# Neighbourhood offsets by DMA from a slanted copy in DRAM, in place of small products on TensorE

## The diff under test

The products, their eviction on VectorE, and the two constant matrices are gone. Eight DMAs write, head by head, a copy of the table in DRAM in which each of the seven row offsets stands 64 times in rows of 128 values; a source step of 127 values per partition then gives each partition its own shift. Sixteen DMAs per layer fetch the offsets from it into `bias`, one after each weight load from the block after `("o", 1)` on, the first behind a wait for the last solve. GpSimd adds the window mask in two instructions, and VectorE waits for them before the scores.

```diff
-    add(("uw", 2), ("scan_v", 2), ("uw", 3), ("b_bias", 0), ("b_bias", 1), ("scan_o", 2), 1, ("b_bias", 2), ("scan_v", 3), ("b_bias", 3),
-        ("scan_o", 3), ("a_sum",), ("b_bias", 4), 1, ("a_gate", 0), ("a_gate", 1), ("b_bias", 5), 1, ("a_out", 0), ("a_out", 1), 2,
-        ("b_bias", 6), ("b_bias", 7))
+    add(("uw", 2), ("scan_v", 2), ("uw", 3), ("scan_o", 2), 1, ("scan_v", 3),
+        ("scan_o", 3), ("a_sum",), 1, ("b_window",), ("a_gate", 0), ("a_gate", 1), 1, ("a_out", 0), ("a_out", 1), 2)
...
+        skew = nc.dram_tensor("skew", (NAH, 7, C, P), F32).ap()
...
                     def gatecols():
...
-                        pe.wait_ge(*room(mb[5], "rpb"))
-                        m = NAH * RPB_R
-                        mm(mb[5].t[0:RPB_C, 0:NAH * 7], rpb[0:m, :], K("pick")[0:m, :], start=True, stop=True).then_inc(mb[5].full, 1)
...
-                    def b_bias(i):
-                        b = mb[i % 2]
-                        pe.wait_ge(*released("rpb"))
-                        pe.wait_ge(*room(b, ("bias", i)))
-                        z1 = K("toeplitz")[0:RPB_C]
-                        for k in range(8):
-                            c = 8 * i + k
-                            last = mm(b.t[0:C, k * 56:(k + 1) * 56], z1[:, GRID - 1 - c:2 * GRID - 1 - c], rpbT[0:RPB_C, :], start=True, stop=True)
-                        last.then_inc(b.full, 1)
...
+                    def load_bias(i):
+
+                        t, half, slot = i // (2 * STEPS), i // STEPS % 2, i % STEPS
+                        row = (CHUNKS[0] + CHUNKS[1])[slot] - CHUNKS[t][half]
+                        if i == 0:
+                            sp.wait_ge(rpb_spread, 16 * NAH)
+                            sp.wait_ge(*filled(("w", STEPS - 1)))
+                        src = bass.AP(skew.tensor, (row + 3) * C * P + GRID - 1, [[P - 1, C], [7 * C * P, NAH], [1, C]])
+                        sp.dma_start(bias[rows_of(half), t, :, slot * C:(slot + 1) * C], src).then_inc(bias_in[t], 16)
+
+                    def spread_rpb(h):
+
+                        table = na_rpb[layer, h]
+                        first = table.offset + 4 * RPB_C + WIN - 1 - (GRID - 1)
+                        src = bass.AP(table.tensor, first, [[RPB_C, 7], [0, C], [1, P]])
+                        sp.dma_start(skew[h], src).then_inc(rpb_spread, 16)
...
                         load_unit(unit)
+                        first = block_no[("c", 3)]
+                        if unit % UN == 0 and 0 <= unit // UN - first < NAH:
+                            spread_rpb(unit // UN - first)
+                        after = unit - (UN * block_no[("o", 1)] + RAW)
+                        if 0 <= after < 2 * NT * STEPS:
+                            load_bias(after)
...
-                    def b_bias(i):
-                        if i == 0:
-                            dve.wait_ge(*filled(("w", STEPS - 1)))
-                        dve.wait_ge(*filled(("bias", i)))
-                        b = bank_of(("bias", i))
-                        src = b.t[0:C, 0:8 * 56].rearrange("p (c h o) -> p h o c", c=8, h=NAH)
-                        for t in range(NT):
-                            for half in range(2):
-                                r = CHUNKS[t][half]
-                                dst = bias[rows_of(half), t].rearrange("p h (k c) -> p h k c", k=STEPS)[:, :, :, 8 * i:8 * i + 8]
-                                win = K("window")[0:C, 8 * i:8 * i + 8][:, None, None, :].to_broadcast([C, NAH, 2, 8])
-
-                                tt(dst[:, :, 0:2], src[:, :, 3 - r:7 - r:3], win, ALU.add)
-                                last = tt(dst[:, :, 2:4], src[:, :, 4 - r:6 - r], win, ALU.add)
-                        last.then_inc(b.free, 1)
...
                     def b_score(t, q):
...
                             n = group_no(t, q)
+                            dve.wait_ge(windowed, t + 1)
...
+                    def b_window():
+                        for t in range(NT):
+                            pool.wait_ge(bias_in[t], 16 * 2 * STEPS)
+                            v = bias[:, t].rearrange("p h (k c) -> p (h k) c", k=STEPS)
+                            pool.tensor_tensor(v, v, over(K("window"), NAH * STEPS), ALU.add).then_inc(windowed, 1)
```

More of the change, by code:

```diff
@@ L103, in constants @@
     out["window"] = np.tile(np.where(win, 0.0, -BIG), (2, 1))
[L105 to L112, removed]
     return {k: np.asarray(v, np.float32) for k, v in out.items()}
@@ L298, in build @@
         sso, rso = small.cut(b=4, h=H), small.cut(b=4, h=H)
-        rpbT = small.cut(a=NAH * 7)
         den, nden = small.cut(s=STEPS, h=H), small.cut(s=STEPS, h=H)
@@ L355, in build @@
         rawp = r.cut(a=P)
-        rpb = r.cut(a=RPB_C)
         btm = sb("btm", NT, 3 * BW)
@@ L476, in build @@
         gained_b = sem("gained_b")
+        bias_in = [sem(f"bias_in{t}") for t in range(NT)]
+        rpb_spread = sem("rpb_spread")
+        windowed = sem("windowed")
         b_max = sem("b_max")
@@ L505, in build @@
         ident, ones = K("ident"), K("ones")
-        PARAMS = 11
+        PARAMS = 10
         def halves(v):
@@ L968, in _ @@
                         b_out=lambda t: y_turn("b", t, mb[5], 1), d_out=lambda t: y_turn("d", t, mb[4], 3),
-                        c_qkt=c_qkt, c_score=c_score, c_turn=c_turn, c_mix=c_mix, b_bias=b_bias, b_turn_in=b_turn_in, b_score=b_score,
+                        c_qkt=c_qkt, c_score=c_score, c_turn=c_turn, c_mix=c_mix, b_turn_in=b_turn_in, b_score=b_score,
                         b_turn=b_turn, b_mix=b_mix, d_prep=d_prep, d_rows=d_rows, d_turn=d_turn, d_scan=d_scan, branch=branch, merge_turn=merged_turn)
@@ L1103, in gatecols @@
                         take("small", small_T[0:32], lambda b: b[0:32, 0:S])
-                        act.wait_ge(*filled("rpb"))
-                        f(rpbT[0:RPB_C], mb[5].t[0:RPB_C, 0:NAH * 7], ACT.Copy).then_inc(mb[5].free, 1)
                     def gatecols_turn():
@@ L1286, in _ @@
                     act.dma_start(w_small[:, :, 16:32], w_in[layer].rearrange("(k p) n -> p k n", p=P)[:, :, D_IF:D_IF + 16]).then_inc(cols_in, 16)
-                    act.dma_start(rpb[0:NAH * RPB_R, :], na_rpb[layer].rearrange("h r c -> (h r) c")).then_inc(params_in, 16)
                     shared = [(g_dn, dn_norm_g[layer]), (g_ml, ml_norm_g[layer]), (g_nq, na_q_norm[layer]), (g_nk, na_k_norm[layer]),
@@ L1741, in _ @@
                         scan_o=scan_o, a_sum=a_sum, a_gate=a_gate, d_gate=d_gate, proj=proj, c_prep=c_prep, c_rotate=c_rotate, c_score=c_score, c_mix=c_mix,
-                        c_sum=c_sum, b_sum=b_sum, b_bias=b_bias, b_square=b_square, b_prep=b_prep, b_score=b_score, b_mix=b_mix, d_prep=d_prep,
+                        c_sum=c_sum, b_sum=b_sum, b_square=b_square, b_prep=b_prep, b_score=b_score, b_mix=b_mix, d_prep=d_prep,
                         d_rows=d_rows, d_m=d_m, d_step=d_step, d_scan=d_scan, d_den=d_den, d_sum=d_sum, branch=branch)
@@ L1928, in _ @@
                     run(norm=norm, rope=make_rope, conv=conv, cols=cols_diagonals, a_norm=a_norm, rows=rows, solve0=solve0, t1=t1, uw=uw, scan_o=scan_o,
-                        a_sum=lambda: sum_rms("a"), d_sum=lambda: sum_rms("d"), c_prep=c_prep, b_prep=b_prep,
+                        a_sum=lambda: sum_rms("a"), d_sum=lambda: sum_rms("d"), c_prep=c_prep, b_prep=b_prep, b_window=b_window,
                         d_prep=d_prep, d_rows=d_rows, d_m=d_m, d_step=d_step, d_scan=d_scan, branch=branch)
```

## The computation

```python
def _neighbourhood_attention(q, k, v, rpb):          # rpb: (heads, 15, 31)
    ...
    s = jnp.einsum('bhrqd,bhrkwd->bhrqkw', qg, kw).astype(F32) * (dh ** -0.5)
    c = jnp.arange(GRID_W)
    c0 = jnp.clip(c - NA_COLS // 2, 0, GRID_W - NA_COLS)
    in_win = (c[None, :] >= c0[:, None]) & (c[None, :] < c0[:, None] + NA_COLS)
    row_off = key_rows - r[:, None] + NA_ROWS - 1
    col_off = jnp.clip(c[None, :] - c[:, None], -(NA_COLS - 1), NA_COLS - 1) + NA_COLS - 1
    bias = rpb[:, row_off[:, None, :, None], col_off[None, :, None, :]]
    s = jnp.where(in_win[:, None, :], s + bias[None].astype(F32), -jnp.inf)
    p = jax.nn.softmax(s.reshape(B, H, rows, GRID_W, kr * GRID_W), axis=-1)
    ...

def reference(x, ...):
    for l in range(DEPTH):
        h = _rms(x, norm_g[l])
        p = jnp.einsum('bsd,de->bse', h, w_in[l])
        ...  # four mixers, then a projection of each, gates, and the output projection
```

## Where the time went without the edit

| | |
|---|---|
| time, median of 3 (lowest to highest) | 1167.95 us (1165.81 to 1168.42) |
| the profiled execution: time, span | 1165.58 us, 1163.7 us |
| TensorE matmul / weight load, busy | 1031.6 us (89%) / 991.0 us (85%) |
| VectorE / ScalarE / GpSimd, busy | 769.8 (66%) / 552.8 (48%) / 306.7 us (26%) |
| queue of SyncE: packets, MB, share of 16 DMA engines | 128454, 129.40 MB, 39.5% |
| mean granted TensorE clock | 0.948 of full speed |

### Profiler output for the unedited kernel

How to read it: one execution, slowest core, us unless ns; L and a number is a source line. 1 busy time by engine, 2 the same in 40 slices (tenths; PEclk the granted TensorE clock), 3 DMA queues, 4 the chain that set the end, 5 groups by cost and what they waited for, 6 DMA issues and landing times.

```text
span 1163.7 us, 22359 instructions
## 1 busy us (share of the span) xinstructions
PE 1031.6 (89%) x8474; PEld 991.0 (85%) x8474; DVE 769.8 (66%) x1289; ACT 552.8 (48%) x1048; POOL 306.7 (26%) x280
## 2 busy tenths in 40 slices
PE   4889779989999898999868897799999998989987
PEld 3889779989889798889758797799898887988986
DVE  4976964675468776576558869546654776765763
ACT  3775434443325555455257654345443345545542
POOL 2462520443420002221024524215514100032110
PEclk9889989999989999999968899899899998999999
DMA  6543323324214334547254353233242252444563
GB/s 179 168 120 110 109 73 92 91 61 121 74 45 138 97 113 119 144 137 208 93 130 145 109 138 86 77 101 100 56 115 59 73 146 73 125 130 117 168 187 110
DMA packets 136023, 131.96 MB, mean 113 GB/s; under 512 B 14172, under 2 KB 134244, under 8 KB 135780
## 3 DMA queue, kind: packets, MB, share of 16 engines
q1 hardware_dynamic: 128454, 129.40, 39.5%
q10 hardware_dynamic: 7454, 1.05, 0.5%
HBM read 127.27 MB, written 3.15 MB: 112 GB/s over the span
## 4 chain that ended last, share of the span: by engine, by line
PE 31%; DVE 10%; ACT 3%; issue 2%; POOL 2%; DMA 1%; ACTq 1%; SPq 0%; POOLq 0%; DVEq 0%
PE pj L599 6%; PE pj L601 5%; PE pj L600 5%; PE mb L722 5%; DVE w_low L1325 3%; PE mb L593 1%; PE mb L599 1%; PE mb L600 1%; PE mb L601 1%; DMA ring<-in_w_in 1%; ACT w_high L1017 1%; DVE big L1400 1%; ACT big L1022 1%; POOL big L1833 1%; PE mb L872 0%
## 5 line engine op out<-in xcount | busy, mean ns | idle before, releaser
L1325 DVE TENSOR_TENSOR w_low<-ring,w_high 128x512 fp32r<-128x512 f32 x464 | 349.9, 778 | 216.6 <-ACT w_high L1017 214.8
L1017 ACT ACTIVATE w_high<-ring 128x512 fp32r<-128x512 f32 x464 | 287.1, 630 | 322.4 <-PE pj L601 234.9
L599 PE MATMUL pj<-w_high,h_high 128*128 128x256 f32 x1184 | 350.4, 296 | 26.8 <-DVE w_low L1325 26.7
L600 PE MATMUL pj<-w_low,h_high 128*128 128x256 f32 x1184 | 340.8, 288 | 0.0
L601 PE MATMUL pj<-w_high,h_low 128*128 128x256 f32 x1184 | 340.3, 287 | 0.0
L599 PEld LDWEIGHTS pj<-w_high,h_high 128*128 128x128 f32 x1184 | 233.5, 197 | 32.5 <-issue 31.2
L600 PEld LDWEIGHTS pj<-w_low,h_high 128*128 128x128 f32 x1184 | 233.5, 197 | 2.0 <-issue 1.9
L601 PEld LDWEIGHTS pj<-w_high,h_low 128*128 128x128 f32 x1184 | 233.0, 197 | 0.0
L1022 ACT ACTIVATE big<-mb 128x512 f32<-128x512 f32 (+2 forms) x188 | 99.9, 559 | 101.6 <-PE mb L722 50.7
L722 PE MATMUL mb<-big 128*128 128x128 f32 x1024 | 133.8, 286 | 13.2 <-POOL big L1833 11.4
L722 PEld LDWEIGHTS mb<-big 128*128 128x128 f32 x1024 | 126.9, 201 | 18.4 <-POOL big L1833 13.5
(11 more groups left out here) (256 smaller groups left out, 1760.7 us busy)
## 6 DMA issues: line engine op xcount, KB each, us to landing
ring<-in_w_in SPq DMA_DIRECT2D x368, 256.0 KB, 3.0
ring<-in_w_branch SPq DMA_DIRECT2D x64, 256.0 KB, 3.2
ring<-in_w_out SPq DMA_DIRECT2D x32, 256.0 KB, 3.0
out_x<-btm SPq DMA_DIRECT2D x12, 256.0 KB, 3.8
btm<-out_x SPq DMA_DIRECT2D x8, 256.0 KB, 4.8
tab<-in_table SPq DMA_DIRECT2D x1, 1340.0 KB, 7.9
btm<-in_x SPq DMA_DIRECT2D x4, 256.0 KB, 4.6
mid<-in_w_in ACTq DMA_DIRECT2D x4, 64.0 KB, 4.6
```

What stands on the lines that cost most here:

```text
L599: mm(o, r32(a), r32(b), start=start, stop=False, skip_group_check=True)
L600: mm(o, r32(a), r32(b_low), start=False, stop=False, skip_group_check=True)
L1017: f(r32(w_high[:, u % PARTS]), ring[:, u % RAW], ACT.Copy).then_inc(w_rounded, 1)
L1325: tt(r32(w_low[:, u % PARTS]), ring[:, u % RAW], w_high[:, u % PARTS], ALU.subtract).then_inc(w_split, 1)
```

## Forecast, written ahead of the run

The prediction took TensorE to bound the kernel from the second triangular solve to the first neighbourhood scores: 16.6 us saved, 3 us given back for both layers, 13.6 us net, so 1154 us, range 1145 to 1166 us.

## Measured

About level: a run takes 0.36% less time than it did.

The changed kernel took 1163.67 us (median of 20 runs, 1154.32 to 1167.73) against 1166.82 us (20 runs, 1165.17 to 1170.61): a ratio of 0.9964, 95% interval 0.9951 to 0.9977. It is faster, by 3.15 us between the medians, where 13.6 us were forecast.

A forecast was written before the change was run, and what follows sets the result against it.

The forecast's parts named there:

- TensorE saves 16.6 us: Behind the second triangular solve, removing 64 small products per layer, 256 trace records, takes 16.6 us off TensorE.
- GpSimd gets two wide additions per layer, with room before they are needed: Before the neighbourhood scores, GpSimd adds the mask in two additions per layer, 6 us each, with room before needed.
- VectorE is relieved of some 36 us that mostly ran beside TensorE: At L1609 and L1610, 64 additions of 283 ns and as many like them leave VectorE, some 36 us.
- The writes of the copy: On the weight queue, 8 DMAs of 229 KB per layer write the copy; no separate cost given.
- The offset loads and the stop of the queue cost 3 us: On the weight queue, 16 offset DMAs per layer and the wait for the solve give back 3 us, both layers.
- at worst the queue falls 30 us per layer behind: 256 B rows cost twice a weight packet; TensorE waits nearly 30 us per layer, 1205 us; chance of slower 0.18.
- the bound: On the weight queue, offset rows take at most a weight packet's 57 ns, so an offset DMA at most 1.8 us.

## Looking back

### Why the prediction was wrong

The prediction expected 16.6 us less work on TensorE, 3 us of it given back because the weight queue stops and carries the offset loads, and so 13.6 us net and 1154 us. The kernel took 1163.7 us and was 3.15 us faster (ratio 0.9964, interval 0.9951 to 0.9977). The direction was right, and the time lies in the forecast range of 1145 to 1166 us, but the saving is a quarter of the forecast.

**The main cause is GpSimd's mask.** With the two mask additions per layer left out, and every DMA of the change kept, the kernel took 1146.6 us, 17.1 us less than with them. With the same additions done by VectorE, somewhat later, and nothing left out, it took 1150.6 us, 13.1 us less. So the mask's work is the smaller part, and GpSimd doing it the larger. How much of the 13.1 us is the later place is not separated: with both additions still on GpSimd and only the second one behind two of its other products, the kernel took 1157.6 us, 6.1 us less, though the one trace of it shows VectorE held for as long and the piece behind the solve no shorter. A mask addition takes GpSimd 4.6 to 5.1 us, and in that time an instruction of VectorE with both operands in SBUF doesn't get on: a split of a weight unit took 4.66 us instead of 0.69, the split of y 4.76 instead of 1.22, while one with an operand in PSUM took its usual 0.68. VectorE splits every weight that TensorE uses and gates the mixer's output. In the piece of layer two behind the solve, 66.1 us long with the mask on GpSimd and 59.5 us with it on VectorE, TensorE waited 1.2 us for a split, 0.9 us for a gate and 0.9 us for products of GpSimd behind its second addition; with the mask on VectorE it waited for none of them. That is about half of the 6.6 us. The other 3.3 us are TensorE's busy time for the same work (57.8 against 54.5 us): behind the last of these waits its granted clock was 0.50 for 3 us, while it stayed at 1.00 with the mask on VectorE.

Point by point:

- *TensorE saves 16.6 us.* This held: its busy time fell by 15.6 us. Where nothing holds it up the work also comes off the path: with the mask on VectorE the piece of layer two behind the solve takes 59.5 us instead of 69.0.
- *GpSimd gets two wide additions per layer, with room before they are needed.* This is the step that failed: it put their cost at nothing. They took 4.5 to 5.1 us each, less than the 6 us expected, and they do end before the scores ask for them. But the room was counted on GpSimd alone, and what they cost is time of VectorE and, behind it, of TensorE: 13.1 us between the kernel with the mask on GpSimd and the one with it on VectorE.
- *VectorE is relieved of some 36 us that mostly ran beside TensorE.* The additions did go, but its busy time fell by only 769.8 - 751.8 = 18.0 us; the rest came back as time in which its other instructions were held. With the mask additions left out its busy time was 730.2 us, 39.6 us less than before.
- *The writes of the copy.* The sum named them and gave them no price. They cost more than the loads: without them the changed kernel took 1157.0 us instead of 1163.7, and added to a kernel with no offset DMA they took it from 1152.8 to 1163.8 us. With writes of 224 KB among them in one queue the weight loads landed in 6.7 us at the median instead of 2.9. With the writes in ScalarE's queue the loads landed in 3.7 us and the kernel took 1160.0 us, so about half of the 6.7 us hangs on the order in the queue.
- *The offset loads and the stop of the queue cost 3 us; at worst the queue falls 30 us per layer behind.* The size is not far off, but it depends on what stands beside it. The loads on top of the writes changed 1163.8 to 1163.7 us; without the writes the kernel with them took 1157.0 us and the one without them 1152.8 us, 4.2 us more. (In both comparisons the mask additions move too.) Issued from ScalarE's queue instead, the loads left 1163.2 us, with 3.6 us more of waits for GpSimd's products. The queue did stop for 11.0 us in each layer; a fall behind by 30 us per layer did not happen. A load's packet of 256 B took about 29 ns, half of the 57 ns that the bound had used.

The parts don't add up exactly. 17.1 us for the mask and 6.7 to 11.0 us for the writes are more than the 13.5 us that lie between 16.6 us and the 3.15 us measured. Without the mask the kernel was 20.3 us faster than before, more than TensorE's saved work, so the work taken off VectorE probably had a worth that the sum had left out; no run shows that alone. And part of each difference is TensorE's granted clock, whose mean over the timed runs was 0.949 before, 0.951 with the change, 0.955 without the mask, 0.953 with the mask on VectorE and 0.955 without any offset DMA. At a mean of 0.951 some 57 us of the span are missing clock, and 0.004 of it is 5 us, as large as several of the effects here. With the writes alone the mean was 0.948; why it is lower than without them (0.955) was not found.

### What to carry to other kernels

Work moved to an idle engine must be priced on every engine that it can block: before a wide SBUF addition goes to GpSimd, look at what VectorE does in the same microseconds, and if it feeds the bottleneck with instructions that read two SBUF operands, leave the addition on VectorE (here it took 2.3 us there, and 4.6 us on GpSimd plus the time in which it held VectorE). A DMA between two places in DRAM is not free just because nothing waits for it soon: in the queue of the weight stream it made the loads around it land in 6.7 us instead of 2.9. When a saving comes back small, cut the same piece of work out of each trace and compare its length, TensorE's busy time and granted clock, and the longest single instruction of each engine, before blaming the queue.

### What the runs showed of the hardware that was not expected

- A VectorE instruction with both operands in SBUF that starts beside a wide GpSimd addition is held for nearly all of it: 0.69 us became 3.65, 4.66, and 1.22 us became 4.76. One with a PSUM operand, in the middle of 7.60 us of such additions, took 0.68 us.
- GpSimd took 4.61 us for 128x2048 (2.25 ns a column), against a mean of 1495 ns for products of 128x512 in the kernel before (2.92 ns a column; the fastest took 1264 ns); VectorE took 2.29 us for 128x2048.
- Waits of 2.1 and 0.9 us close together, with TensorE busy 1.18 of 4 us, were followed by 3 us at a granted clock of 0.50; the wait of 2.1 us by itself, in the kernel with the mask on VectorE, was followed by 1.00.
- Sixteen loads per layer in rows of 256 B, 2.1 MB, between the weight loads cost 0 to 4.2 us for both layers; eight writes per layer of 224 KB in rows of 512 B, 1.8 MB, cost 6.7 to 11.0 us for both layers.
- Runs of one kernel spread with the granted clock: with the change 20 runs lay within 13.4 us, and those with a lower mean clock were mostly the slower ones (1154.3 us at 0.962, 1167.7 us at 0.946). The kernel before lay within 5.4 us in 20 runs, but within 8.6 and 10.2 us in two later series of 21 and 17, so the wider spread is not shown to come from the change.
